# Gated embedding of layer 0: three weight loads of layer 1 wait for tiles 6, 9 and 12

## The chip, the cores and the metric

The kernel runs on the 8 cores of one Trainium2 chip, one sequence of the batch on each, with no traffic between the cores. The metric is the device time of the slowest core in microseconds (us), lower is better. Each core has its compute engines (TensorE, or PE, for matmuls; VectorE, or DVE; ScalarE, or ACT; GpSimd, or POOL), SyncE (SP), which here only starts transfers, and 16 DMA engines.

## The reference

Two layers of a decoder trunk. Each layer has a mixer (linear attention beside dilated attention), an MLP with squared ReLU, and then a gated embedding:

```
h = h + rmsnorm(mix @ w_out, post_mix_g)
h = h + rmsnorm(square(relu(rmsnorm(h, pre_mlp_g) @ w_mlp_in)) @ w_mlp_out, post_mlp_g)
h = h + sigmoid(h @ w_ple_gate) * (p @ w_ple_proj)        # the gated embedding
```

A sequence has 2048 positions of width 1024; p has width 256. The next layer begins with `rmsnorm(h, pre_mix_g) @ w_in`, where `w_in` has 3088 columns that are used in pieces of 512.

## The kernel before

Every engine has an instruction stream of its own, written out by hand, with semaphores between them; nothing reorders them. A `wait_ge` on an engine holds everything behind it on that engine. There are two paths for transfers. GpSimd starts all that turn float32 into bfloat16 on the way, that is all weights (the software queue, q0). SyncE starts the rest, the DMA transposes among them (the hardware queue, q1). Both are served by the same 16 DMA engines.

**The gated embedding** (`ple`, one function per engine) handles 16 tiles of 128 positions. For tile t, ScalarE casts the rows of `h` into `xsP` (`cast`, L1139), SyncE transposes them by DMA into `hT`, a ring of four (`turned`, L1606), TensorE does 16 matmuls with `wgt` (`p_gate`) and 4 with `wpp` (L829, which counts `p_proj` up by one for each half tile, so by two for a tile), ScalarE does the sigmoid, VectorE multiplies (L1472) and adds to `h` (L1474, `v_ple`).

**SyncE's order** there: `turned(t + 4)`, in layer 0 the broadcast of `gpre` at t = 3 (L1673), for t of 13 and up a transpose for the next layer (`turned_next`, L1604), then a wait for `v_ple` of tile t, and the write of tile t to DRAM (L1678 to `h_between` in layer 0, L1683 to `out` in layer 1). So `turned(t + 4)` stands behind the write of tile t - 1, and TensorE needs it four tiles on. After tile 15 SyncE does the other transposes of the next layer.

**GpSimd's order** at that point (`pool`): `wpp` and the first half of `pT`; once VectorE is through with its scratch `tmp4` in tile 13's residual, the second half of `pT` (L1574); when `h` of the last residual is written, `wbV` with the first value columns of layer 1 (L1578), as `wbV` lies over `tmp4`; then `gla_first(1)`: a memset, the narrow `wglr` (L1502), four small `wa2` (L1505; the profile prints it as `wa`), `wbB` (L1506) with query and key columns, a wait for `p_proj` (half of `wbA` holds the first half of `pT`, which tiles 0 to 7 read), and `wbA` (L1509). Each of `wbV`, `wbB` and `wbA` is read as 2 MB of float32 and lands as 1 MB of bfloat16. A wait for the end of the embedding and the memset of `Vst` follow (L1513).

**Behind the embedding** the front of layer 1 uses `wbV` at once (16 tiles, `xnT` from the transposes of `turned_next`, one VectorE scaling and one copy a tile); the linear attention then uses `wglr`, `wa2`, `wbB` and `wbA` in that order.

Of the kernel before, what the change touches and what calls it, by code (L numbers as in the profile page):

```python
# [127 lines left out]
def build(n_layers=DEPTH):  # L128
    nc = bass.Bass("TRN2", target_bir_lowering=False)
# [166 lines left out]
    def S(name):  # L296
        return nc.alloc_semaphore(name)
# [15 lines left out]
    p_m1, p_m2, p_blk, p_gate, p_proj = S("p_m1"), S("p_m2"), S("p_blk"), S("p_gate"), S("p_proj")  # L313
# [24 lines left out]
    def n_xs(l, u):  # L338

        return l * 32 + u + 1  # L340
# [1151 lines left out]
    def pool():  # L1492
        dma = nc.gpsimd.dma_start

        def cols(w_ap, c0, n):
            return w_ap[:, c0:c0 + n].rearrange("(kc p) c -> p kc c", p=128)

        def gla_first(l):
            if l == 0:
                nc.gpsimd.wait_ge(a_nss, 8)  # L1500
            nc.gpsimd.memset(wa2[:, :, :], 0.0).then_inc(o_wa2, 1)
            dma(out=wglr[:, :, :], in_=cols(w_in_d[l], 1536, 32)).then_inc(d_wglr, 16)  # L1502
            nc.gpsimd.wait_ge(o_wa2, l + 1)
            for tg in range(4):
                dma(out=wa2[32 * tg:32 * tg + 16, tg, :], in_=w_a2_d[l]).then_inc(d_wa2, 16)  # L1505
            dma(out=wbB[:, :, :], in_=cols(w_in_d[l], 0, 512)).then_inc(d_wB, 16)  # L1506
            if l > 0:
                nc.gpsimd.wait_ge(p_proj, (l * 16 - 8) * 2)
            dma(out=wbA[:, :, :], in_=cols(w_in_d[l], 512, 512)).then_inc(d_wA, 16)  # L1509
            if l > 0:  # L1510
                nc.gpsimd.wait_ge(p_proj, l * 32)
                nc.gpsimd.wait_ge(v_ple, l * 32)
                nc.gpsimd.memset(Vst[:, :, :].rearrange("p t (i o e) -> p (t i) o e", o=3, e=64)[:, :, 1, :], 1.0).then_inc(o_one, 1)  # L1513

        dma(out=ident[:, :], in_=ident_d).then_inc(d_ident, 16)
        dma(out=wbV[:, :, :], in_=cols(w_in_d[0], 2576, 512)).then_inc(d_wV, 16)
        gla_first(0)
        for l in range(n_layers):


            if l > 0:
                nc.gpsimd.wait_ge(o_one, l)
                nc.gpsimd.wait_ge(v_est, l * 32)
                nc.gpsimd.wait_ge(a_ess, l * 16)
            nc.gpsimd.memset(qgz[64:128, :, 0, :], 0.0).then_inc(o_zero, 1)
            nc.gpsimd.memset(qgz[0:64, :, 1, :], 0.0).then_inc(o_zero, 1)
            nc.gpsimd.wait_ge(p_v, 16 * (l + 1))
            dma(out=wbV[:, :, :], in_=cols(w_in_d[l], 1024, 512)).then_inc(d_wV, 16)

            nc.gpsimd.wait_ge(a_nss, l * 32 + 16)  # L1530
            if l == 0:
                nc.gpsimd.wait_ge(a_xs, 16)
            else:
                nc.gpsimd.wait_ge(v_xs, n_xs(l - 1, 31))
                nc.gpsimd.wait_ge(d_hs, 256 * l)
            dma(out=biasM[:, :, :, :, :], in_=bias_d.rearrange("p (k r a q) -> p k r a q", k=5, r=4, a=2)).then_inc(d_bias, 16)

            nc.gpsimd.wait_ge(p_gv, (l + 1) * 16)
            dma(out=wbA[:, :, :], in_=cols(w_in_d[l], 1552, 512)).then_inc(d_wA, 16)
            nc.gpsimd.wait_ge(p_gk, (l + 1) * 8)  # L1540
            dma(out=wbB[:, :, :], in_=cols(w_in_d[l], 2064, 512)).then_inc(d_wB, 16)

            nc.gpsimd.wait_ge(p_dqk, (l * 4 + 4) * 8)
            for nb_ in range(2):
                dma(out=wout[:, :, nb_ * 512:(nb_ + 1) * 512], in_=cols(w_out_d[l], nb_ * 512, 512)).then_inc(d_wout, 16)

            for i in range(32):
                hf, j = i // 16, i % 16
                wb = wbs[i % 2]
                if i >= 2:  # L1550
                    hp, jp = (i - 2) // 16, (i - 2) % 16
                    if jp < 8:
                        nc.gpsimd.wait_ge(p_m1, (l * 2 + hp) * 64 + (jp + 1) * 8)
                    elif jp % 4 < 3:
                        nc.gpsimd.wait_ge(p_blk, (l * 2 + hp) * 6 + (jp - 8) // 4 * 3 + jp % 4 + 1)
                    else:
                        nc.gpsimd.wait_ge(p_m2, (l * 2 + hp) * 16 + (jp - 8) // 4 * 8 + 8)
                if j < 8:
                    src = cols(w1_d[l], j * 512, 512)
                else:  # L1560
                    src = cols(w2_d[l, (j % 4) * 1024:(j % 4 + 1) * 1024], (j - 8) // 4 * 512, 512)
                dma(out=wb[:, :, :], in_=src).then_inc(d_wA if i % 2 == 0 else d_wB, 16)
                if 26 <= i < 30:

                    kc = 2 * (i - 26)
                    dma(out=wgt[:, kc:kc + 2, :], in_=wg_d[l].rearrange("(kc p) c -> p kc c", p=128)[:, kc:kc + 2, :]).then_inc(d_wg, 16)

            pv = p_d[l].rearrange("(kc p) t -> p kc t", p=128)
            nc.gpsimd.wait_ge(p_blk, (l + 1) * 12)
            dma(out=wpp[:, :, :], in_=wp_d[l].rearrange("(kc p) c -> p kc c", p=128)).then_inc(d_wpp, 16)  # L1570
            dma(out=pT0[:, :, :], in_=pv[:, :, 0:1024]).then_inc(d_pT, 16)
            nc.gpsimd.wait_ge(v_est, (l + 1) * 32)
            nc.gpsimd.wait_ge(d_pT, 16 * (2 * l + 1))
            dma(out=pT1[:, :, :], in_=pv[:, :, 1024:2048]).then_inc(d_pT, 16)  # L1574
            if l + 1 < n_layers:

                nc.gpsimd.wait_ge(v_h, l * 32 + 32)
                dma(out=wbV[:, :, :], in_=cols(w_in_d[l + 1], 2576, 512)).then_inc(d_wV, 16)  # L1578
                nc.gpsimd.wait_ge(p_m2, (l * 2 + 2) * 16)
                gla_first(l + 1)  # L1580
# [106 lines left out]
    act()  # L1687
    dve()
    pool()
    sp()  # L1690
    return nc
# [45 lines left out]
```

## Time and profile before

| what | us |
| --- | --- |
| median of 3 runs | 1820.18 |
| all runs | 1817.06, 1820.18, 2001.83 |
| profiled execution, device time | 1817.38 |
| its span on the slowest core (core 5) | 1816.3 |
| spans of the 8 cores | 1804.9 to 1816.3 |
| TensorE busy on core 5 | 1729.4 (95%) |

Times in the profile count from the first instruction of the core. Of the span of core 5, layer 0's embedding takes the stretch from about 839 to 928 us, the front of layer 1 the stretch from 928 to 961, and layer 1's embedding is the last one, from about 1740 on. The profile gives for every transfer the time from its issue until it has landed, and for every stretch the packets that each queue moved.

### The profile page before, as it was taken

The numbers are of one execution on the slowest core, as the hardware profiler recorded it, in microseconds if no ns is written. First come the engines' busy times: TensorE is split into PE (matmuls) and PEld (weight loads), VectorE is DVE, ScalarE is ACT, GpSimd is POOL, SyncE is SP. The second block draws the span as 40 slices with busy tenths as digits, with TensorE's granted clock in tenths as the row PEclk, the third lists the DMA queues.
The fourth block names the chain that finished last, engine by engine and source line by source line (L and its number), as shares of the span: only waits on it lengthen the run. The fifth ranks groups of instructions, "written<-read, shape, count | busy, mean of one in ns | idle before, by whom it ended". The sixth has DMA issues, their size and how long they took to land.

```text
span 1816.3 us, 32620 instructions; the slowest of 8 cores (1804.9 to 1816.3 us)
## 1 busy us (share of the span) xinstructions
PE 1729.4 (95%) x11824; PEld 857.3 (47%) x11824; DVE 894.3 (49%) x1197; ACT 841.6 (46%) x1416; POOL 107.2 (6%) x118
## 2 busy tenths in 40 slices
PE   5999998999999999999699999989999999999998
PEld 2444566544444444444244456655444444444443
DVE  4557667785410155006385576767844002550075
ACT  7457767754401244016444587667544003440063
POOL 3000000000000000101020000000000000001000
PEclk9999999999999999999899999999999999999999
DMA  9803424955584565675976042357354754456565
GB/s 232 150 1 48 106 54 89 215 112 70 81 128 70 75 84 75 93 106 92 234 163 133 1 93 61 92 93 230 65 83 70 119 86 75 70 82 111 87 140 173
DMA packets 241227, 188.03 MB, mean 104 GB/s; under 512 B 139824, under 2 KB 226096, under 8 KB 240816
## 3 DMA queue, kind: packets, MB, share of 16 engines
q0 software_dynamic: 89776, 94.08, 35.5%
q1 hardware_dynamic: 151296, 91.85, 19.9%
q8 instruction: 100, 1.64, 0.4%
q14 instruction: 55, 0.45, 0.1%
HBM read 235.95 MB, written 23.07 MB: 143 GB/s over the span
## 4 chain that ended last, share of the span: by engine, by line
PE 84%; DVE 4%; issue 3%; ACT 3%; DMA 3%; SPq 2%; DVEq 0%; ACTq 0%; POOL 0%; POOLq 0%
PE pp L384 39%; PE pp L794 23%; PE pp L746 6%; PE pp L621 5%; PE pp L706 4%; PE pp L645 2%; PE pp L667 2%; PE pp L583 1%; SPq L1611 1%; DVE tmp L1435 1%; PE pp L566 1%; DMA wbV<-w_in 1%; ACT ebf L1013 1%; DVE h L1438 1%; DMA hT<-xsP 1%
## 5 line engine op out<-in xcount | busy, mean ns | idle before, releaser
L1450 DVE SCALAR_TENSOR_TENSOR hidT<-pp,sqr 128x512 bf16<-128x512 f32 x256 | 175.2, 690 | 412.6 <-ACT sqr L1093 412.5
L1093 ACT ACTIVATE sqr<-pp 128x512 f32<-128x512 f32 x256 | 152.8, 597 | 237.4 <-PE pp L384 208.4
L384 PE MATMUL pp<-x2T,wbA 128*128 128x512 bf16 x1024 | 223.6, 379 | 0.0
L384 PE MATMUL pp<-x2T,wbB 128*128 128x512 bf16 x1024 | 223.6, 379 | 0.0
L794 PE MATMUL pp<-wbA,hidT 128*128 128x512 bf16 x1024 | 223.6, 379 | 0.0
L794 PE MATMUL pp<-wbB,hidT 128*128 128x512 bf16 x1024 | 223.6, 379 | 0.0
L1113 ACT COPY fbuf<-pp 128x512 f32<-128x512 f32 x64 | 37.2, 582 | 381.1 <-PE pp L794 381.1
L1013 ACT ACTIVATE ebf<-pp 128x1024 bf16<-128x1024 f32 (+1 forms) x152 | 145.9, 1009 | 72.3 <-PE pp L667 71.2
L794 PEld LDWEIGHTS pp<-wbB,hidT 128*128 128x128 bf16 x1024 | 100.2, 98 | 120.8
L384 PEld LDWEIGHTS pp<-x2T,wbB 128*128 128x128 bf16 x1024 | 100.2, 98 | 120.8
L384 PEld LDWEIGHTS pp<-x2T,wbA 128*128 128x128 bf16 x1024 | 100.2, 98 | 120.8
L794 PEld LDWEIGHTS pp<-wbA,hidT 128*128 128x128 bf16 x1024 | 100.2, 98 | 120.8
L1435 DVE SCALAR_TENSOR_TENSOR tmp<-fbuf,rstd,gbc 128x1024 f32<-128x1024 f32 x32 | 41.1, 1284 | 214.9 <-ACT rstd L1130 195.9
L384 PE MATMUL pp<-wgt,hT 128*128 128x512 bf16 x512 | 120.3, 390 | 16.3 <-DMA hT<-xsP 11.8
L746 PE MATMUL pp<-wout,mixT 128*128 128x512 bf16 x512 | 110.9, 379 | 0.0
L706 PE MATMUL pp<-ebf,Vn 128*128 128x128 bf16 x1200 | 93.9, 226 | 17.2 <-DVE sums L1376 10.3
L706 PEld LDWEIGHTS pp<-ebf,Vn 128*128 128x128 bf16 x1200 | 75.0, 101 | 36.6 <-issue 20.6
L384 PEld LDWEIGHTS pp<-wgt,hT 128*128 128x128 bf16 x512 | 50.8, 100 | 81.3 <-issue 25.0
L746 PEld LDWEIGHTS pp<-wout,mixT 128*128 128x128 bf16 x512 | 50.1, 98 | 59.9
L645 PE MATMUL pp<-biasM,ident_sb 64*64 64x512 bf16 (+1 forms) x608 | 61.9, 396 | 10.1 <-ACT ebf L1013 8.7
L1158 ACT ACTIVATE sgm<-pp 128x512 f32<-128x512 f32 x64 | 37.7, 598 | 68.2 <-PE pp L384 59.9
L384 PE MATMUL pp<-wbV,xnT 128*128 128x512 bf16 x256 | 60.3, 388 | 6.8 <-DMA wbV<-w_in 2.9
(148 smaller groups left out, 2155.7 us busy)
## 6 DMA issues: line engine op xcount, KB each, us to landing
h<-x SPq DMA_DIRECT2D x32, 512.0 KB, 11.6
wbA<-w_mlp_in POOLq DMA_DIRECT2D x16, 1024.0 KB, 10.8
wbB<-w_mlp_in POOLq DMA_DIRECT2D x16, 1024.0 KB, 10.8
wbA<-w_mlp_out POOLq DMA_DIRECT2D x16, 1024.0 KB, 9.7
wbB<-w_mlp_out POOLq DMA_DIRECT2D x16, 1024.0 KB, 9.7
Vn<-v_natural SPq DMA_DIRECT2D x16, 768.0 KB, 5.8
h_between<-h SPq DMA_DIRECT2D x16, 512.0 KB, 4.3
h<-h_between SPq DMA_DIRECT2D x16, 512.0 KB, 13.9
```

The lines of the kernel that those rows point to most:

```text
L384: ins = nc.tensor.matmul(ps, lhsT=lhs_list[i], rhs=rhs_list[i], start=(i == 0), stop=(i == n - 1))
L621: ins = nc.tensor.matmul(bank(7), lhsT=wbs[j % 2][:, dc, pr * 128:(pr + 1) * 128], rhs=xnT[:, dc, tsl], start=(dc == 0), stop=(dc == 7), s ...
L645: nc.tensor.matmul(bank(2 * (g % 2) + hh)[64 * kh:64 * kh + 64, lo:512], lhsT=ident[rows, rows], rhs=biasM[rows, kind, pr, kh, :].unsqueez ...
L706: ins = nc.tensor.matmul(oc, lhsT=vt, rhs=ebf[:, (l * NX + x) % NE, hh * 512 + i * 128:hh * 512 + (i + 1) * 128], start=first, stop=(i == ...
L746: ins = nc.tensor.matmul(PP[t % 4][:, nb_ * 512:(nb_ + 1) * 512], lhsT=mixT[:, kc, t * 128:(t + 1) * 128], rhs=wout[:, kc, nb_ * 512:(nb_ ...
L794: ins = nc.tensor.matmul(bank(OB[tt]), lhsT=hidT[:, blk * 8 + fc, tt * 128:(tt + 1) * 128], rhs=wb[:, fc, :], start=(blk == 0 and fc == 0) ...
L1013: act_(out=ebf[:, g % NE, :].rearrange("p (h q) -> p h q", h=2)[:, :, lo:512], in_=PP[g % 2][:, :].rearrange("p (h q) -> p h q", h=2)[:, : ...
L1093: act_(out=sqr[:, q % 2, :], in_=bank(HB[q % 4]), func=AF.Square).then_inc(a_hsq, 1)
L1113: nc.scalar.copy(out=fbuf[:, tt, ch * 512:(ch + 1) * 512], in_=bank(OB[tt])).then_inc(a_fb, 1)
L1158: act_(out=sgm[:, t % 2, nb_, :], in_=bank((t % 2) * 2 + nb_), func=AF.Sigmoid).then_inc(a_sg, 1)
L1435: v.scalar_tensor_tensor(out=tmp4[:, :], in0=fbuf[:, i % 8, :], scalar=rstd[:, i % 8:i % 8 + 1], in1=gbc[:, 0, :], op0=ALU.mult, op1=ALU.m ...
L1450: v.scalar_tensor_tensor(out=hidT[:, fb * 4 + q // 2, (q % 2) * 512:(q % 2 + 1) * 512], in0=bank(HB[q % 4]), scalar=0.0, in1=sqr[:, q % 2, ...
```

## The change

In layer 0's embedding (l of the call is 1 in `gla_first`, 0 in the main loop), `wbV` gets a wait for `p_proj` of 12, that is for the end of tile 5, so it goes out behind six tiles; everything behind it in the stream (the memset, `wglr`, `wa2`) comes later with it. `wbB` gets a wait for `p_proj` of 18 (nine tiles), and that of `wbA` is raised from 16 (eight tiles) to 24 (twelve tiles). No transfer and no computation is added or removed, and layer 0's own first loads keep their place.

```
--- before.py
+++ after.py
@@ -1503,9 +1503,11 @@
             nc.gpsimd.wait_ge(o_wa2, l + 1)
             for tg in range(4):
                 dma(out=wa2[32 * tg:32 * tg + 16, tg, :], in_=w_a2_d[l]).then_inc(d_wa2, 16)
+            if l > 0:
+                nc.gpsimd.wait_ge(p_proj, (l * 16 - 7) * 2)
             dma(out=wbB[:, :, :], in_=cols(w_in_d[l], 0, 512)).then_inc(d_wB, 16)
             if l > 0:
-                nc.gpsimd.wait_ge(p_proj, (l * 16 - 8) * 2)
+                nc.gpsimd.wait_ge(p_proj, (l * 16 - 4) * 2)
             dma(out=wbA[:, :, :], in_=cols(w_in_d[l], 512, 512)).then_inc(d_wA, 16)
             if l > 0:
                 nc.gpsimd.wait_ge(p_proj, l * 32)
@@ -1575,6 +1577,7 @@
             if l + 1 < n_layers:
 
                 nc.gpsimd.wait_ge(v_h, l * 32 + 32)
+                nc.gpsimd.wait_ge(p_proj, (l * 16 + 6) * 2)
                 dma(out=wbV[:, :, :], in_=cols(w_in_d[l + 1], 2576, 512)).then_inc(d_wV, 16)
                 nc.gpsimd.wait_ge(p_m2, (l * 2 + 2) * 16)
                 gla_first(l + 1)
```

## Rows read from the trace of the kernel before

**Rows 1.** Cores: span and mean granted TensorE clock of two of the eight.
```profile
core 1: 1814.2 us, clock 0.989
...
core 5: 1816.3 us, clock 0.990
```

**Rows 2.** Timeline, TensorE, core 5, embedding of layer 0: start, length, [idle before <-what ended it].
```profile
847.54 3.61 PE L384 MATMUL pp<-wgt,hT 128*128 128x512 bf16 x16 [1.34 <-ACT sgm L1158]
...
874.60 6.50 PE L384 MATMUL pp<-wgt,hT 128*128 128x512 bf16 x16 [8.57 <-DMA hT<-xsP]
...
888.41 3.61 PE L384 MATMUL pp<-wgt,hT 128*128 128x512 bf16 x16 [2.13 <-DMA hT<-xs]
...
900.42 5.30 PE L384 MATMUL pp<-wgt,hT 128*128 128x512 bf16 x16 [3.22 <-DMA hT<-xsP]
...
928.41 3.61 PE L384 MATMUL pp<-wbV,xnT 128*128 128x512 bf16 x16 [0.24 <-issue]
```

**Rows 3.** Timeline, TensorE, core 5, embedding of layer 1: tile 2, tile 10 and the end.
```profile
1749.35 3.61 PE L384 MATMUL pp<-wgt,hT 128*128 128x512 bf16 x16 [1.03 <-ACT sgm L1158]
...
1784.97 3.62 PE L384 MATMUL pp<-wgt,hT 128*128 128x512 bf16 x16
...
1810.01 1.03 PE L384 MATMUL pp<-wpp,pT 128*128 128x512 bf16 x4
```

**Rows 4.** Timeline, TensorE, core 1: tile 2 of layer 0's embedding, and the front's first tile.
```profile
849.43 3.61 PE L384 MATMUL pp<-wgt,hT 128*128 128x512 bf16 x16 [1.38 <-ACT sgm L1158]
...
927.18 3.61 PE L384 MATMUL pp<-wbV,xnT 128*128 128x512 bf16 x16 [0.24 <-issue]
```

**Rows 5.** Timeline, POOL, core 5: the issues of the three loads.
```profile
855.21 0.90 POOL L1578 DMA_DIRECT2D wbV<-w_in  x1 [0.57 <-DVE h L1438]
...
859.82 0.94 POOL L1506 DMA_DIRECT2D wbB<-w_in  x1
...
886.86 0.90 POOL L1509 DMA_DIRECT2D wbA<-w_in  x1 [26.09 <-PE pp L384]
```

**Rows 6.** DMA issues, one each: transposes at 858.0, 890.2, 1766.5, 1773.1; us to landing.
```profile
hT<-xsP SPq DMA_TRANSPOSE x1, 16.3
...
hT<-xsP SPq DMA_TRANSPOSE x1, 12.2
...
hT<-xs SPq DMA_TRANSPOSE x1, 4.6
...
hT<-xsP SPq DMA_TRANSPOSE x1, 3.3
```

**Rows 7.** DMA queues from 870 to 880 us: packets, MB, share of the stretch.
```profile
q0 software_dynamic: 1972, 0.91, 72.2%
q1 hardware_dynamic: 1984, 1.15, 54.4%
```

**Rows 8.** DMA queues from 1775 to 1792.3 us, four quiet tiles of layer 1.
```profile
q1 hardware_dynamic: 4842, 3.16, 63.8%
```

**Rows 9.** Stretches: engines busy, granted clock, DMA share, GB/s; behind a stall, and quiet.
```profile
875.00:880.00 5.00, 5.00 (x13) 1.79 (x12) 0.00 (x0) 0.60 (x1) 0.00 (x0) 0.50 1.28 189
...
1779.30:1783.60 4.30, 4.30 (x22) 1.95 (x20) 2.68 (x4) 2.13 (x3) 0.00 (x0) 1.00 0.63 182
```

**Rows 10.** DMA queues from 712 to 725 us: one load of a weight block alone.
```profile
q0 software_dynamic: 1040, 1.05, 52.4%
```

**Rows 11.** DMA queues from 853 to 907 us: all software-queue packets of the embedding.
```profile
q0 software_dynamic: 4560, 3.77, 56.7%
```

**Rows 12.** Timeline, SyncE: tile 10's transpose in layer 1, and the front's first one.
```profile
1773.14 1.24 SPq L1611 DMA_TRANSPOSE hT<-xsP  x1
...
921.03 1.25 SPq L1604 DMA_TRANSPOSE xnT<-xsM  x1
```

**Rows 13.** DMA issues: `pT`'s second half in layer 1, `wbA` in layer 0; us to landing.
```profile
pT<-p POOLq DMA_DIRECT2D x1, 512.0 KB, 8.4
...
wbA<-w_in POOLq DMA_DIRECT2D x1, 1024.0 KB, 13.1
```

More of the change, by code:

```diff
@@ L1505, in gla_first @@
                 dma(out=wa2[32 * tg:32 * tg + 16, tg, :], in_=w_a2_d[l]).then_inc(d_wa2, 16)
+            if l > 0:
+                nc.gpsimd.wait_ge(p_proj, (l * 16 - 7) * 2)
             dma(out=wbB[:, :, :], in_=cols(w_in_d[l], 0, 512)).then_inc(d_wB, 16)
             if l > 0:
-                nc.gpsimd.wait_ge(p_proj, (l * 16 - 8) * 2)
+                nc.gpsimd.wait_ge(p_proj, (l * 16 - 4) * 2)
             dma(out=wbA[:, :, :], in_=cols(w_in_d[l], 512, 512)).then_inc(d_wA, 16)
@@ L1577, in pool @@
                 nc.gpsimd.wait_ge(v_h, l * 32 + 32)
+                nc.gpsimd.wait_ge(p_proj, (l * 16 + 6) * 2)
                 dma(out=wbV[:, :, :], in_=cols(w_in_d[l + 1], 2576, 512)).then_inc(d_wV, 16)
```

## The prediction
> **What bounds the kernel now.** I start with the cores [rows 1]: TensorE's clock is high on all, and core 5 sets the time, core 1 is 2.1 us behind it. Next the timeline of TensorE through layer 0's embedding [rows 2]: from tile 2 at 847.54 to the front's first matmul at 928.41 it takes 80.9 us, with three idle times put down to `hT`, the transposed tiles: 8.57, 2.13 and 3.22 us, 13.9 in all. Behind the first and the third the 16 matmuls of a tile take 6.50 and 5.30 us in place of 3.61, as the granted clock was down (0.50 of full speed from 875 to 880 us [rows 9], that is 1.2 GHz and not 2.4) after TensorE had stood idle: another 4.6 us. The same stretch in layer 1, where no weights are loaded for a next layer, goes from 1749.35 to 1811.0 with no such idle time [rows 3], 61.7 us, and one tile takes 4.32 us. So layer 0 loses 80.9 - 0.2 - 61.7 = 19 us against it on core 5, and the idle and slow times above explain 18.5 of them. Core 1 needs 77.75 us [rows 4], a loss of 15.8.
>
> Third, the issues on POOL and the landings. `wbV` goes out at 855.21 and `wbB` at 859.82, `wbA` at 886.86 [rows 5]. A transpose issued at 858.0, into the first two, lands after 16.3 us, one at 890.2 beside `wbA` alone after 12.2; in the quiet of layer 1 it is 3.3 [rows 6]. There the transpose of tile 10 is issued at 1773.14 [rows 12] and tile 10 starts at 1784.97 [rows 3], so a landing may take 11.8 us before TensorE waits: the spare time is 11.8 - 3.3 = 8.5 us.
>
> **Why a load delays a transpose.** From 870 to 880 us the software queue moved 1972 packets and the hardware queue 1984 [rows 7]: packet for packet. A tile on the hardware queue (one transpose and one write) is 4842 / 4 = 1210 packets [rows 8] and, alone, 0.63 x 4.32 = 2.7 us of all 16 engines [rows 9]. One load is 1040 packets and, alone, 0.524 x 13 = 6.8 us of them [rows 10]. While a load is worked off, 1040 hardware packets pass with it: 0.86 tile, worth 3.7 us of TensorE's schedule, in 6.8 + 0.86 x 2.7 = 9.1 us. So **each load sets the transposes back by 5.4 us**. Where no load is in the way, a tile passes in 2.7 us and not 4.32, so 0.6 us is won back per us. The small ones (`wglr`, `wa2`) are 4560 - 3 x 1040 - about 270 for `pT` = 1170 packets [rows 11], nearly a tile in some 4.5 us: 0.3 us of setback.
>
> Tried on the kernel as it is: two loads and the small ones, 11.1 us, about 5 for `pT` in front of them (the first transpose took 16.3 us, not 11.8) give 16; less the spare 8.5 that is 7.5 to 9 of stall, and the trace has 8.57 and then 2.13. A gap of some 4 us gives back 2.3, `wbA` takes 5.4: 3.1, and the trace has 3.22. The reckoning is short by 1 to 2 us in 13.9.
>
> **The change, part by part.** *wbV, with the memset, wglr and wa2 behind it, waits for tile 5.* The first six tiles run as in layer 1: tile 6 starts at 847.54 + 4 x 4.32 + 1.1 (the small VectorE wait that both layers have) = 866, and not at 874.6. `pT`'s second half stays in the early tiles; alone in layer 1 it takes 8.4 us [rows 13] and TensorE waits for nothing. `wbV` then lands before 885 and is wanted only after tile 15, after 909; `wglr` is wanted behind all 16 tiles of the front. Nothing on POOL but these transfers is behind the new waits, and its next item waits for the end of the embedding anyway. Cost of the three new or raised waits themselves: none, covered by these distances (without that cover a load would cost the 9 to 18 us of its landing). Setback: on entry about 2 us (a transpose behind `pT` in layer 1 lands in 4.6 and not 3.3 [rows 6], and layer 0 has the `gpre` broadcast besides, half a load in size: an estimate), then 5.4 + 0.3, so 7.7 of 8.5 at 880.6. No stall.
> *wbB behind nine tiles*, at 879 to 880, goes out before that backlog is worked off: 7.7 + 5.4 = 13.1 at 890, less 8.5: **a stall of 4.6 us**. A stall of 3.22 us cost 1.7 in slow clock [rows 2], so 1.7 more.
> *wbA behind twelve tiles*, at 891.8 + 4.6 + 1 = 897.4: a gap of 7.4 us wins back 4.4, so 8.5 - 4.4 + 5.4 = 9.5, **a stall of 1.0 us**.
> Left of the loss: 4.6 + 1.7 + 1.0 = 7.3 us. Core 5 gains 18.5 - 7.3 = 11, to 1805; core 1 gains 15.8 - 7.3 = 8.5, to 1805.7, and becomes the slowest. Against the profiled 1816.3 the span falls by 10.6, and I take off 1 us for the shortfall of my reckoning: 9.6, 1806.7, and 1807.8 as device time. The profiled execution (1817.4) is 2.8 below the median shown, and 0.3 above the fastest run; the middle of the two lower runs, 1818.6, is 1.2 above it, so I name 1809.
>
> Bounds. A single load under the embedding has one near row, `wbA` now: with a backlog in front of it it comes with 3.22 us idle and 1.7 of slow clock. Three times that is 14.8, the upper bound of what is left, nearly all of the loss of core 1. Lower: a transpose beside `wbA` took 12.2 us where 11.8 is free, so three loads that each meet an empty queue cost 3 x 0.4 = 1.2. I take 7.3, between them, since the second load meets a backlog and the third hardly.
>
> A rule of the Trainium skill speaks against the change: "DMA: Bandwidth & Descriptors", section "Queues, rings and completion order", says that each DMA engine takes turns between the queues that have work, a packet of each at a time. By that rule alone the setback depends on how many packets the loads have, not on when they come, and by it the sum would be that of the first rival below, 1817. The trace agrees on the turns [rows 7].
>
> **Rivals.** *The setback is only moved (18%).* The same 4290 packets (4560 less `pT`) go against the same tiles, so if the gaps between the loads close, because each takes 13 us and not 9 beside the traffic, no time is won back: 3 x 5.4 + 0.3 + 2 - 8.5 = 10 us of idle and up to 4.6 of slow clock, 14.6 left, a gain of 1 to 4: about 1817. For it: `wbA` now took 13.1 us to land [rows 13], and the marks of nine and twelve tiles are 13 us apart. Against: part of that landing is waiting for the queue ahead. This is the outcome that the rule of the Trainium skill on taking turns (same page and section) stands for.
> *Single loads are nearly free (25%).* What is left is the lower bound, 1.2: core 1 at 1814.2 - 14.6 = 1799.6, some 1802 as a time. For it: layer 1 with 0.5 MB beside its transposes has no wait at all. Against: a full load is twice that.
> *The third load runs into the front (7%).* At twelve tiles `wbA` may still be in flight, near 908, when SyncE issues the front's first transpose; it is issued some 7 us ahead of its use now (921.03 against 928.41) [rows 2, 12]. If it takes 12.2 and not 3.3 us, and each of the next ones too, the front starts 12.2 - 7.4 = 5 us late and the two transposes behind it add 3 each, with 2.9 of slow clock: 14, against a gain of 9.6: about 4 us slower than now, 1823. It decides if `wbA` lands later than about 908; by the sum it lands at 907.
> *The change doesn't do what it says*: the waits are on counts that rise by two a tile, and the loads are issued before these counts now, so they must move; under 1%.
>
> **How the numbers follow.** Forecast 50%, 1809, its own range 1804 to 1814; the rivals 18, 25 and 7%. The range runs from 1800 (the free single loads, with the 1 to 2 us by which executions differ) to 1819 (the moved setback), which leaves out the slow rival and some edges. A change of 2% is 36 us, about what a measurement of this kernel can tell from no change here. All that can be gained is 19 us and the front isn't helped, so faster by over 2% has 1%; slower by that much would need the third rival three times over: 2%. Within 2%: 97%.
>
> **What would show it.** Right: tile 6 of layer 0 starts within 19.5 us of tile 2 on every core; the first wait for `hT` is in tiles 11 to 12, under 6 us; transposes beside the loads land in 8 to 13 us; the stretch from tile 2 to the front is 67 to 71 us; the front keeps its length; the gain lies in that stretch alone. Wrong: a stall of 5 us or more at tile 9 or 10 (a single load does more than the packet count says), no `hT` wait at all, or waits of the front for `xnT` above its few us now.

## The result and the profile after

The changed kernel takes 1814.33 us (median of 20 runs, 1820.11 for the kernel before in as many). The ratio is 0.9962, 95% interval 0.9952 to 0.9973: 6.9 us faster, clear of noise, and well within 2%. The forecast was 1809, so the time lies in the range, and the gain is 6.9 us where 8.5 to 11 were reckoned for the single cores and 9.6 for the whole. In some executions of either kernel a part of the cores runs at a lower granted clock and takes longer; the ratios leave these executions out.

The profiled execution took 1811.84 us. Its cores (span, mean granted clock):

```profile
core 0: 1798.6 us, clock 0.994
core 1: 1810.8 us, clock 0.992
...
core 5: 1809.6 us, clock 0.991
```

Here core 1 sets the time in place of core 5, as forecast; in the 14 executions behind the ratio it did so in two only. And it hardly gained in the stretch that matters. I measure on every core the stretch from TensorE's tile 2 of layer 0's embedding to the front's first matmul, as in [rows 2, 4]:

| stretch, us | core 0 | 1 | 2 | 3 | 4 | 5 | 6 | 7 | mean |
| --- | --- | --- | --- | --- | --- | --- | --- | --- | --- |
| before | 78.4 | 77.8 | 78.6 | 79.1 | 75.9 | 80.9 | 82.5 | 76.4 | 78.7 |
| changed | 68.1 | 77.3 | 72.9 | 73.2 | 70.5 | 76.8 | 71.4 | 72.9 | 72.9 |

The floor is the 61.7 us of layer 1 [rows 3]. So on average 17.0 us were lost before and 11.2 are lost now; the prediction left 7.3, plus 1. The front after it takes 32.7 us on average, 32.9 before: nothing moved there. The mean span of the cores fell by 4.9 us (1810.7 to 1805.9), so the gain lies in this stretch.

Timeline of TensorE on core 1 through the stretch (start, length, operation, idle time before it and what ended it), first the two waits of the kernel before, at tiles 6 and 8, then the changed kernel:

```profile
875.34 6.22 PE L384 MATMUL pp<-wgt,hT 128*128 128x512 bf16 x16 [7.45 <-DMA hT<-xsP]
...
890.31 5.30 PE L384 MATMUL pp<-wgt,hT 128*128 128x512 bf16 x16 [3.09 <-DMA hT<-xs]
```

```profile
848.93 3.61 PE L384 MATMUL pp<-wgt,hT 128*128 128x512 bf16 x16 [1.38 <-ACT sgm L1158]
...
881.80 5.18 PE L384 MATMUL pp<-wgt,hT 128*128 128x512 bf16 x16 [5.77 <-DMA hT<-xs]
...
889.72 3.61 PE L384 MATMUL pp<-wgt,hT 128*128 128x512 bf16 x16 [1.87 <-DMA hT<-xs]
...
901.90 5.30 PE L384 MATMUL pp<-wgt,hT 128*128 128x512 bf16 x16 [3.39 <-DMA hT<-xsP]
...
926.19 3.61 PE L384 MATMUL pp<-wbV,xnT 128*128 128x512 bf16 x16 [0.24 <-issue]
```

The 7.45 us at tile 6 (8.57 on core 5 [rows 2]) are gone, and other waits have come: at tiles 8 (5.77), 9 (1.87) and 11 (3.39). The last was forecast at tiles 11 and 12 at 4.6. The first two weren't: the first load was to pass without a stall. GpSimd's timeline on the same core shows the three loads in their new places:

```profile
867.94 0.90 POOL L1581 DMA_DIRECT2D wbV<-w_in  x1 [11.94 <-PE pp L384]
...
888.42 0.93 POOL L1508 DMA_DIRECT2D wbB<-w_in  x1 [15.84 <-PE pp L384]
908.64 0.90 POOL L1511 DMA_DIRECT2D wbA<-w_in  x1 [19.29 <-PE pp L384]
```

And these are the issues of `gpre` at 865.8, of the transposes of tiles 8 and 9 at 866.9 and 870.4, and of `wbV`, with the time to landing:

```profile
gpre<-pre_mix_g SPq DMA_DIRECT2D x1, 512.0 KB, 7.2
...
hT<-xs SPq DMA_TRANSPOSE x1, 14.5
...
hT<-xs SPq DMA_TRANSPOSE x1, 19.0
...
wbV<-w_in POOLq DMA_DIRECT2D x1, 1024.0 KB, 20.6
```

Tile 8's transpose is issued a microsecond before `wbV` and still takes 14.5 us, so something ahead of `wbV` may be in the way. Here is the hardware queue from 869 to 872 us and from 870 to 872 (packets, MB, share of the stretch), and both queues from 880 to 888, when the load is going:

```profile
q1 hardware_dynamic: 136, 0.54, 104.5%
...
q1 hardware_dynamic: 65, 0.25, 108.7%
...
q0 software_dynamic: 1194, 0.77, 72.9%
q1 hardware_dynamic: 1203, 0.82, 58.0%
```

From 869 to 872 no packet of a load moved yet. All but 4 of the 65 packets are of 4 KB, and they took 1.087 x 2 x 16 / 65 = 0.54 us each; over the whole three microseconds it is 1.045 x 3 x 16 / 136 = 0.37. A broadcast of `gpre` is 128 such packets, 512 KB read from one row of 4 KB. The size of a packet alone isn't the reason. In the quiet of layer 1 (core 1 of the kernel before, 1774 to 1775 us) 102 packets, 88 of them 4 KB pieces of the writes, took 0.883 x 16 / 102 = 0.14 us each:

```profile
q1 hardware_dynamic: 102, 0.36, 88.3%
```

Later the queues take turns as in [rows 7].

### The profile page after: what moved, and what is told of

Read it like the earlier page. It is cut to its first block, busy times and chain, and to the rows that moved or that the text cites. A ratio compares the mean times of both kernels' runs of the same rounds, so it can differ in the third digit from the quotient of the medians.

```text
span 1810.8 us, 32622 instructions; the slowest of 8 cores (1798.6 to 1810.8 us)
## 1 busy us (share of the span) xinstructions
PE 1726.9 (95%) x11824; PEld 855.6 (47%) x11824; DVE 894.6 (49%) x1197; ACT 843.2 (47%) x1416; POOL 107.2 (6%) x118
## 4 chain that ended last, share of the span: by engine, by line
PE 83%; DVE 5%; issue 3%; DMA 3%; ACT 3%; SPq 1%; DVEq 0%; ACTq 0%; POOL 0%; POOLq 0%
PE pp L384 39%; PE pp L794 22%; PE pp L746 6%; PE pp L621 4%; PE pp L706 3%; PE pp L645 2%; PE pp L667 2%; PE pp L583 1%; DVE tmp L1435 1%; PE pp L566 1%; DMA wbV<-w_in 1%; ACT ebf L1013 1%; SPq L1614 1%; DVE h L1438 1%; DMA hT<-xsP 1%
## 5 line engine op out<-in xcount | busy, mean ns | idle before, releaser
L1013 ACT ACTIVATE ebf<-pp 128x1024 bf16<-128x1024 f32 (+1 forms) x152 | 146.0, 1009 | 71.5 <-PE pp L667 70.5
L1435 DVE SCALAR_TENSOR_TENSOR tmp<-fbuf,rstd,gbc 128x1024 f32<-128x1024 f32 x32 | 41.1, 1284 | 214.9 <-ACT rstd L1130 195.9
L384 PE MATMUL pp<-wgt,hT 128*128 128x512 bf16 x512 | 119.0, 387 | 14.2 <-DMA hT<-xs 7.6
L645 PE MATMUL pp<-biasM,ident_sb 64*64 64x512 bf16 (+1 forms) x608 | 62.4, 398 | 10.2 <-ACT ebf L1013 8.8
```

Source lines behind the costliest of these rows:

```text
L384: ins = nc.tensor.matmul(ps, lhsT=lhs_list[i], rhs=rhs_list[i], start=(i == 0), stop=(i == n - 1))
L645: nc.tensor.matmul(bank(2 * (g % 2) + hh)[64 * kh:64 * kh + 64, lo:512], lhsT=ident[rows, rows], rhs=biasM[rows, kind, pr, kh, :].unsqueez ...
L1013: act_(out=ebf[:, g % NE, :].rearrange("p (h q) -> p h q", h=2)[:, :, lo:512], in_=PP[g % 2][:, :].rearrange("p (h q) -> p h q", h=2)[:, : ...
L1435: v.scalar_tensor_tensor(out=tmp4[:, :], in0=fbuf[:, i % 8, :], scalar=rstd[:, i % 8:i % 8 + 1], in1=gbc[:, 0, :], op0=ALU.mult, op1=ALU.m ...
```

## The experiments

Theory A is the prediction's: loads set the transposes back by their packets, and only gaps between the loads win time back. Theory B: what counts is only that the loads come after tile 5. Theory C: `gpre` and the slow entry are what the reckoning missed. Theory D: the loads' work beside the tiles is too much for the DMA engines wherever it is put. "Stretch" is the mean over the cores as above.

### One part of the change at a time

**Only the wait of `wbV`.**

```
-            if l > 0:
-                nc.gpsimd.wait_ge(p_proj, (l * 16 - 7) * 2)
             dma(out=wbB[:, :, :], ...
-                nc.gpsimd.wait_ge(p_proj, (l * 16 - 4) * 2)
+                nc.gpsimd.wait_ge(p_proj, (l * 16 - 8) * 2)
```

> The changed kernel with the wait ahead of wbB taken away and that of wbA back at eight tiles; only the wait of wbV for tile 5 is left. Stretch here is the time of TensorE from tile 2 of layer 0's embedding to the front's first matmul, as a mean over the 8 cores: 78.7 us before the change, 72.9 with it. Theory A (a setback by packets, won back only in gaps between loads): three loads and the small ones now stand behind one another from 866 us on, so 2 + 3 x 5.4 + 0.3 - 8.5 = 10 us idle and some 3 of slow clock, a stretch of 74 to 77. Theory B (what counts is that tile 5 is reached before the loads, however they follow): 73. Theory C (the slow entry, gpre and the first packets of wbV, makes the most of what is left): near 73 too, with the first stall as in the changed kernel.

Measured: ratio to the kernel before 1.0019 (0.9962 to 1.0076), stretch 76.2 us, idle on `hT` 9.9 us on average. Theory A had 10 us idle and 74 to 77; the wait of `wbV` alone gives 2.5 of the change's 5.8 us, against B. Both steps are near the 2 us by which single executions differ (below), but the places of the waits are clearer. Tiles 8 and 9 wait 4.5 us on average, as in the changed kernel (4.7), and tiles 10 to 12 wait 5.4 us where the changed kernel has 2.8. That difference is what the later waits of `wbB` and `wbA` are worth behind a late `wbV`. Core 1 (TensorE):

```profile
885.77 5.98 PE L384 MATMUL pp<-wgt,hT 128*128 128x512 bf16 x16 [5.49 <-DMA hT<-xs]
...
901.84 6.47 PE L384 MATMUL pp<-wgt,hT 128*128 128x512 bf16 x16 [4.91 <-DMA hT<-xsP]
```

**Only the waits of `wbB` and `wbA`.**

```
-                nc.gpsimd.wait_ge(p_proj, (l * 16 + 6) * 2)
                 dma(out=wbV[:, :, :], ...
```

> The changed kernel with the wait ahead of wbV taken away: wbV goes out near 855 us as in the kernel before, wbB behind nine tiles and wbA behind twelve. Theory A (packets and gaps): one setback from pT, wbV and the small ones, 2 + 5 + 5.7 - 8.5 = 4.2 us idle and 1.7 of slow clock near tile 6 to 8, then a gap before wbB that wins back nearly all of it and no further stall above 2 us: a stretch of 67 to 70 and a time below the changed kernel's by 2 to 5 us. Theory B (wbV beside pT is what costs, 8.6 us idle at tile 6 as before): a stretch of 74 to 77, slower than the changed kernel.

Measured: ratio 0.9952 (0.9900 to 1.0004), stretch 72.9. Cores 2 and 3 needed 79.2 and 77.5 us at a lower granted clock (core 2 below), and the mean of the other six is 71.0. Cores (span, mean granted clock):

```profile
core 1: 1810.2 us, clock 0.991
core 2: 1829.2 us, clock 0.977
```

There is one stall, at tile 6, and next to nothing after it. Core 1:

```profile
879.07 6.05 PE L384 MATMUL pp<-wgt,hT 128*128 128x512 bf16 x16 [7.72 <-DMA hT<-xsP]
```

So in the stretch the last two waits alone are worth as much as all three, and B falls: `wbV` goes out as early as before. The same packets as before go against the same tiles, so the setback is also not merely moved. The time ratio alone would not show it, as its interval reaches 1. The size misses A's range of 67 to 70 by a microsecond: 6.5 us of stall on average, 4.2 reckoned.

### What `gpre` costs

**All loads behind the embedding.** `wbV`'s wait is for 16 tiles in place of 6.

> The changed kernel with wbV waiting for the end of the embedding (16 tiles) and not for tile 5, so all three loads and the small ones come behind it. The stretch shows the embedding without weight loads but with the gpre broadcast; the front waits for wbV, so the whole is slower. Theory A: stretch 62 to 63, as in layer 1. Theory C (gpre is a cost by itself): 65 or more, with idle time on hT near tile 8. The front is some 12 to 18 us late in either case, so about 1812 to 1825 us in all.

Measured: 1822.27 us, ratio 1.0000 (0.9970 to 1.0030). On no core does TensorE wait for `hT`. The stretch as defined (74.0) holds the wait for `wbV` here, so I read the end of the embedding, on core 0:

```profile
847.66 3.61 PE L384 MATMUL pp<-wgt,hT 128*128 128x512 bf16 x16 [1.33 <-ACT sgm L1158]
...
908.30 1.03 PE L384 MATMUL pp<-wpp,pT 128*128 128x512 bf16 x4
922.78 9.27 PE L384 MATMUL pp<-wbV,xnT 128*128 128x512 bf16 x32 [13.45 <-DMA wbV<-w_in]
```

From tile 2 to the end it is 61.7 us, as in layer 1: the loads are the whole loss, and `gpre` by itself costs nothing. It can only count together with a load. The price of having no load here is the 13.45 us of the last row, and a front of 41.1 us on average in place of 32.7.

**`gpre` at tile 9.** `t == 3` becomes `t == 9` in SyncE's loop.

> The changed kernel with the broadcast of gpre issued by SyncE at tile 9 and not at tile 3, away from the start of wbV. Theory C (gpre's slow packets just ahead of wbV are the missing backlog, 4 us and not the 1 that was reckoned): the first stall, at tile 8 of core 1, shrinks by 3 us or goes, and the stretch falls by 2 to 4 us from 72.9. Theory A as reckoned (gpre is 128 packets among 1200 a tile): within 1 us of 72.9, as it only moves the same packets.

Measured: 1810.84 us, ratio 0.9920 (0.9873 to 0.9966), stretch 73.1, so in the stretch no gain. That is what A expects; but the idle time moved. On core 1 the 5.77 us at tile 8 are gone, tile 9 waits 2.48, and one of 3.16 came at tile 15, behind `wbA`. On average tiles 8 and 9 wait 2.3 us in place of 4.7, and tiles 13 to 15 wait 2.5 in place of 0.2:

```profile
883.43 5.30 PE L384 MATMUL pp<-wgt,hT 128*128 128x512 bf16 x16 [2.48 <-DMA hT<-xs]
...
896.11 5.30 PE L384 MATMUL pp<-wgt,hT 128*128 128x512 bf16 x16 [2.20 <-DMA hT<-xsP]
...
918.39 4.95 PE L384 MATMUL pp<-wgt,hT 128*128 128x512 bf16 x16 [3.16 <-DMA hT<-xsP]
```

The interval of the time ratio overlaps that of the changed kernel, so I take no verdict from the 1810.84. The moved idle time asks whether `gpre` has a price of its own wherever it meets a load.

**`gpre` out of the embedding.** A buffer of its own, loaded when the MLP's last matmul is done:

```
+    cur[0] = base + 60 * 1024
+    gnx = at("gnx", [128, 1, D], F32)
...
             for t in range(4):
+                if l + 1 < n_layers and t == 2:
...
+                        nc.sync.wait_ge(p_m2, (l * 2 + 2) * 16)
+                        dma(out=gnx[:, :, :], in_=pre_mix_d[l + 1:l + 2, :].partition_broadcast(128)).then_inc(d_gpre, 16)
                 turned(l, t)
```

> The changed kernel with the gain of the next layer in a buffer of its own, loaded by SyncE at the end of the MLP (near 839 us, where the DMA engines are idle) and not at tile 3. Theory A as reckoned (gpre is half a load in bytes, 1 us of backlog): the stretch falls from 72.9 by 1 to 2 us. Theory C, changed after moving it to tile 9 only moved the idle time (gpre takes some 4 us of the engines wherever it stands beside loads): it falls by 3 to 5 us, to 68 to 70, and the stalls at tiles 8 and 9 shrink to below 2 us.

Measured: 1807.70 us, ratio 0.9935 (0.9897 to 0.9974), stretch 68.5: 4.4 us less, in C's range and outside A's. On core 1 tile 8 doesn't wait at all and tile 9 waits 0.57 us; the transpose of tile 8, 14.5 us before, lands in 4.9; `gnx` itself lands in 3.8 near 835 us, before the embedding. `wbV` lands in 11.3 to 14.0 us on all cores, in place of 14.2 to 20.6. The last line is the hardware queue while `gnx` moves alone (834.6 to 838.6 us), 0.422 x 4 x 16 / 144 = 0.19 us a packet:

```profile
876.63 3.61 PE L386 MATMUL pp<-wgt,hT 128*128 128x512 bf16 x16 [0.57 <-DMA hT<-xs]
...
887.55 3.61 PE L386 MATMUL pp<-wgt,hT 128*128 128x512 bf16 x16 [1.82 <-DMA hT<-xsP]
894.61 5.30 PE L386 MATMUL pp<-wgt,hT 128*128 128x512 bf16 x16 [2.58 <-DMA hT<-xs]
...
hT<-xs SPq DMA_TRANSPOSE x1, 4.9
...
gnx<-pre_mix_g SPq DMA_DIRECT2D x1, 512.0 KB, 3.8
...
q1 hardware_dynamic: 144, 0.52, 42.2%
```

**`gpre` twice.** The dose in the other direction: a second broadcast right behind the first.

> The changed kernel with a second broadcast of the same gain, into a buffer that nothing reads, right behind gpre at tile 3. Theory C (a broadcast takes some 4 us of all DMA engines, 4.4 by the stretch of the kernel with gpre out): the first stall grows and the stretch rises by 3 to 5 us, to 76 to 78, the time to near the kernel before. Theory A as first reckoned (1 us for a broadcast; the gain with gpre out came from elsewhere, or from the spread of single executions): 73 to 74.5.

Measured: 1818.05 us, ratio 0.9977 (0.9961 to 0.9993), stretch 76.1. Idle on `hT`, averaged over the cores, goes 4.8, 7.7 (8.9 in a second execution, below), 11.3 us with none, one and two broadcasts: 3.3 us for each on average. The time ratio and the stretch of 76.1 aren't clear of the changed kernel's (0.9963 and 74.9 the second time); the place of the waits is. At tiles 8 and 9 together TensorE waits 1.3, 4.7 (5.1 the second time) and 9.6 us on average over the cores, and the least of any core with two (7.93) is above the most of any with one (7.87, in the second execution). Core 1:

```profile
886.11 6.16 PE L386 MATMUL pp<-wgt,hT 128*128 128x512 bf16 x16 [8.80 <-DMA hT<-xs]
```

**Only the last waits, `gpre` out.** Both edits together, `wbV` near 855 us.

> The kernel with only the waits of wbB and wbA (wbV near 855 us), and the next gain in its own buffer loaded near 839. There the one stall, 4.7 to 8.0 us at tile 6, came on transposes issued before gpre. Theory A: stall unchanged in place and within 1 us in size, the small ones at tiles 14 and 15 gone; stretch 70 to 71. Theory C: gpre was served in the same backlog, so 3 us or more less: 67 to 68.

Measured: 1810.77 us, ratio 0.9936 (0.9902 to 0.9970), stretch 71.8, a stall of 4.9 to 8.6 us at tile 6 (7.21 on core 1). Unchanged, as A has it, and C falls in this form: where the stall comes ahead of `gpre`, taking `gpre` out gives nothing. The idle times of about 1 us at tile 15 stayed, against A. Beside the kernel with all three waits and `gpre` out (68.5) this is also the worth of the wait of `wbV`: 3.3 us without the broadcast, and nothing with it (71.0 with the last waits only, against 72.9 and 74.9).

### How far one execution differs from the next

> The changed kernel itself, a second time, to see how far one profiled execution differs from the next. If the stretch is a fair measure, its mean over the cores is 71 to 75 (72.9 the first time) and its time 9 to 13 us above that of the kernel with gpre out is not expected, but 5 to 7 us is. If it is below 70, the differences of 1 to 4 us between the kernels so far mean little.

Measured: ratio 0.9963 (0.9948 to 0.9977), stretch 74.9, idle on `hT` 8.9. So two executions of one kernel differ by 2 us in the stretch, and from this one pair I take no meaning from differences below that. What it can carry is the step from 72.9 and 74.9 to 68.5. In time the step isn't shown as clearly: the two kernels were timed beside different runs of the kernel before, and against it they stand at 0.9963 and 0.9935, with intervals that overlap.

### Other ways to place the loads

**Quarters.** Each load in four pieces, one each behind four tiles, five tiles and so on up to fifteen, the small ones behind the first, and `gpre` at tile 3 as before.

```
+PIECES = ((4, 'V', 0, 2), (5, 'V', 2, 4), ... (14, 'A', 4, 6), (15, 'A', 6, 8))
...
+                for n, (done, which, k0, k1) in enumerate(PIECES):
+                    nc.gpsimd.wait_ge(p_proj, (l * 16 + done) * 2)
+                    piece(l + 1, which, k0, k1)
...
```

> The kernel before with each of the three loads cut into quarters, one quarter behind each of tiles 4 to 15 (the small ones behind the first), gpre at tile 3 as before. Theory A: a tile and a quarter need 2.7 + 1.7 = 4.4 us of the DMA engines against 4.32, so the backlog of pT, gpre and the small ones stays and hardly grows: idle time 0 to 4 us, a stretch of 63 to 67. Theory D: as the whole amount is the same as in the changed kernel, a stretch near 73.

Measured: 1810.20 us, ratio 0.9942 (0.9909 to 0.9974), stretch 71.4, idle 7.1. Neither theory's number. With A's sum corrected for `gpre`, 66 to 70, it still misses. On core 2 the stalls came early, at tiles 6, 7 and 8, 1.55, 1.53 and 4.61 us, while `pT`, `gpre` and the small ones were in the queues; behind tile 8 there were none.

**Halves, and what can go before the embedding.** `gpre` out; half of `wbA`, `wglr` and `wa2` near 840 us; five halves behind five, seven, nine, eleven and thirteen tiles.

> The kernel before with: the next gain in its own buffer as in the kernel with gpre out; the free half of wbA loaded at 837 us, once the first two transposes have landed, and wglr and wa2 at 839; the other five halves of wbV, wbB and wbA behind tiles 5, 7, 9, 11 and 13. Theory A (packets set the transposes back, gaps win it back): a half sets back 2.7 us and the gap of two tiles less its own 4.6 us wins back 2.3, so the backlog never reaches 8.5 us: no idle time on hT above 1 us, a stretch of 62 to 64, a time 13 to 17 us below the kernel before (1803 to 1807). Theory D (the loads' own work beside the tiles is too much for the DMA engines wherever it is put): idle time of 4 us or more stays, stretch 68 and up.

Measured: 1809.67 us, ratio 0.9931 (0.9895 to 0.9967), stretch 67.4. The cores fall apart: 61.9 and 62.5 us on cores 4 and 2, 66 to 71 on the others. The 61.84 us of core 4's stretch, and the same readings on core 0, whose tile 2 starts 5.7 us later (engines busy in the order PE, PEld, DVE, ACT, POOL, then granted clock, DMA share, GB/s):

```profile
847.86:909.70 61.84, 60.86 (x280) 27.00 (x280) 46.49 (x67) 45.36 (x73) 4.48 (x6) 1.00 1.07 227
...
847.86:909.70 61.84, 54.87 (x247) 23.98 (x251) 43.50 (x61) 45.20 (x72) 5.80 (x9) 1.00 1.12 189
```

Core 4 reaches the floor with two and a half loads in it, so D can't be right as a law; core 0 moved 189 GB/s in its 61.84 us at a larger share. Theory A gave 62 to 64 for all. Six cores of eight miss that.

**The change's waits, `gpre` out, small loads early.**

> The changed kernel's three waits, gpre out, and wglr and wa2 loaded near 839 us, before the embedding, in place of behind wbV. Theory A: 1170 packets less behind wbV end its backlog 4.5 us sooner, which lets wbB start on a shorter one: 1 to 3 us less than the 68.5 of the kernel with gpre out, 65.5 to 67.5, and the stall at tiles 11 and 12 shrinks. Rival: small packets pass at the side, as they are little work (26 ns each): 68 to 69.

Measured: 1810.01 us, ratio 0.9934 (0.9912 to 0.9955), stretch 68.9. The rival's 68 to 69. A's nearest value, 67.5, is 1.4 us away, so it speaks for the rival (`wglr` and `wa2` cost nothing worth moving) without excluding A.

**And half of `wbA` early.**

> As the kernel with gpre out and the small ones early, and besides the free half of wbA loaded before the embedding, so that wbV stands behind tile 6, wbB behind 9 and half of wbA behind 12. Theory A: 2.7 us less setback at the end, no stall behind wbA: 64 to 66. Rival D (what goes wrong in the middle is other cores' traffic, as the spread from 62 to 71 between cores of the kernel with halves hints): 67 to 69 with cores far apart, and no better in time than 1807.

Measured: 1809.25 us, ratio 0.9924 (0.9903 to 0.9946), stretch 67.4, from 62.4 to 71.1. The stretch is in the range of the rival named for this run (traffic of other cores sets the middle), 1.4 us above A's 66. The ratio is the best of those with `gpre` out; from them (0.9931 to 0.9936) it can't be told apart. From the changed kernel's 0.9963 (0.9948 to 0.9977), timed beside the same runs, it is just clear, the only such interval among the kernels with `gpre` out. Timed together on one chip, the executions of this kernel and of the one above that count took 1803.3 to 1810.3 us, the changed kernel's 1812.8 to 1816.6.

## Why the prediction was right, and where it missed

*What bounds the stage: right.* The loss is `hT` waits and the slow clock behind them, and with the loads out of the way it is 0: 61.7 us in layer 0 as well. The range of 1800 to 1819 held the first rival too, so that the time fell in it says little; the steps decide.

*Packet for packet, and gaps win back: right in direction, short in size.* The two queues took turns in the changed kernel too (1194 to 1203). That a load's place matters only through the gaps forecast the two half changes: 76.2 where 74 to 77 was expected, and one stall with nothing behind it. By the rule on taking turns alone the place of the loads would not count; the kernel with only the last waits has the same packets and a stretch 7.7 us shorter than before. The Trainium skill, in "DMA: Bandwidth & Descriptors", section "Queues, rings and completion order", has the engines take turns packet by packet, which the trace bears out; but the time of a packet isn't one price: 0.37 us for those of 869 to 872, and 6.8 x 16 / 1040 = 0.10 for a load's [rows 10].

*The entry backlog: the step that failed.* The sum set 2 us for "a transpose behind `pT`", "and layer 0 has the `gpre` broadcast besides, half a load in size". The transpose behind `pT` accounts for 1.3 of the 2, which leaves 0.7 for the broadcast. Half a load in size, at the load's own price, would have been 6.8 / 2 = 3.4 us; only by the number of its packets, 128 beside the 1040 of a load, is it small. In the kernel with two broadcasts the first landed at 873.7 and the second at 877.2 on core 1, so one takes 3.5 us of the queue; taking it out gave 4.4 us of stretch. With 3.5 to 4.4 in place of 0.7, the backlog at 880.6 is 7.7 + 2.8 to 3.7 = 10.5 to 11.4 against the spare 8.5: a stall of 2 to 3 us at tiles 8 and 9, where the sum had none. The trace has 4.7 us there on average (2.55 on core 0, 7.64 on core 1), of which 1.3 stay with `gpre` out.

*The length of a load: also too short.* 9.1 + 4.5 = 13.6 us were set for `wbV` and the small ones. On core 0 they took from 864.3 to 882.4, on core 1 from 867.9 to 892.8. A part of this is `gpre` again, as `wbV` landed sooner without it (11.3 to 14.0 us). Another part is that packets took longer: on core 1 from 876 to 878 us a software-queue packet took 0.35 us (79 packets, 87.5%), from 881 to 883 it was 0.10 (170 packets, 53.8%). What made them slow isn't shown. In the kernel with the last waits only, where `gpre` plays no part in the stall, 6.5 us stood against 4.2. The check on the kernel before had warned more than the prediction says: its own terms are 7.6 + 3.1 = 10.7 us against the 13.9 in the trace, 3.2 short (1.8 with its upper 9), and I took off just 1.

*The third load: 1.0 us forecast.* From tile 13 on core 1 waits 0.45 us, core 5 0.87 and core 7 0.19, the others not at all, and in the second execution it is 0.9 on average: right.

*The three new waits cost nothing: right.* Nothing waits for `wbV` or `wglr` at the front, which keeps its length. *The slowest core* is core 1: right by luck, since in most executions it is another (above), and since it gained 0.5 us in the stretch where 8.5 was forecast; its span fell by 3.4, of which 1.9 came in the front (33.5 to 31.6 us).

Of what was to show the steps: tile 6 within 19.5 us of tile 2 came true; the first `hT` wait in tiles 11 to 12, a landing of 8 to 13 us for all (6.8 to 19.0 for tiles 8 and 9) and a stretch of 67 to 71 did not. "A stall of 5 us or more at tile 9 or 10" was named as a sign against the packet count, and core 1 has 5.77 at tile 8, and 5.31 at tile 9 in the second execution: that sign. The sum with the measured term, 7.3 + 1 + 3, is about 11 left of the loss; the two executions show 11.2 and 13.2. That this comes so near is in part luck, as errors cancel: the sum had no idle time at tiles 8 and 9 and 4.6 us at tiles 11 and 12, the trace has 4.7 and 2.8.

Of the rivals, "the setback is only moved" and "single loads are nearly free" were at 1817 and 1802; 1814 lies between the forecast and the first. Reckoned as the forecast was, the first stands nearer: it leaves core 1 at 1814.2 - 1.2 = 1813.0, 3.3 below 1816.3, or 1815.3. Its 14.6 us of loss is also nearer to the second execution's 13.2 than the forecast's 7.3. Its condition, 13 us for a load and not 9, is also near what the trace has: `wbB` took 13.7 to 17.2 us to land and `wbA` 11.1 to 16.4, and on core 1 `wbB` went out before `wglr` had landed. But a gap before `wbA` remained (905.1 to 908.6 on core 1), without gaps the stretch is 76.2, and with `wbV` set apart from the other two the same packets cost one stall. So the truth lies between the two. The third load didn't run into the front.

*Open:* why cores of one execution differ by 9 to 10 us in the stretch with the same program, and not the same cores each time. `wbV` took 18.6 to 20.6 us to land on cores 1, 5 and 7, 14.2 to 15.3 on cores 0, 4 and 6, and 15.8 and 17.1 on cores 2 and 3. The cores' traffic could meet at the memory, and packets are slow at times when the core's own queues move few of them, but each core's times count from its own start, so the traces can't be laid side by side. No run here took the cores' traffic apart, so the cause isn't settled.

## What to carry to other kernels

When transfers of two queues meet, multiply the number of packets by the time of one, and measure that time: a transfer with few packets may still stand ahead of everything (128 at 0.37 us against a load's 1040 at 0.10). Price each transfer in the contended stretch, those that don't move too, before saying that a load fits into the spare time; here the one that was left in place made most of the error. Then the first cure is to take such a transfer to where the engines are idle: `gpre` out took a further 4.4 us off the stretch, where the change itself took 5.8 off. In time that is about 0.3% beside 0.4%, with intervals that overlap but for one of the three kernels that keep the waits and have `gpre` out.

## What the runs showed that was not expected

A broadcast of one 4 KB row to 128 partitions costs by where it stands: alone its packets took 0.19 us each, in the embedding 0.37 (0.54 in two of three microseconds), and there it held the queue for 3.5 us. Alone it lands in 3.8 us, which gives no sign of that. Why the packets were slower isn't shown; no load of the same core was moving yet.

SyncE's own issues stretch too where the backlog stands. On core 1 of the changed kernel the issue of tile 10's transpose took 6.52 us, where it takes 1.24 on core 5 in layer 1 [rows 12]. All that stands behind it in SyncE's stream comes later, and its time to landing does not show that:

```profile
880.25 6.52 SPq L1614 DMA_TRANSPOSE hT<-xsP  x1
```

And spreading the same loads finer gives little. With `gpre` out and the same small parts early, halves and whole loads are at the same 67.4 us of stretch. With `gpre` in its place, quarters are at 71.4 and whole loads at 72.9 and 74.9, little more than the 2 us by which executions differ.
